# The output bank of the attentions opened after the transposes, and ScalarE's copies placed ahead of both exponentials

## The chip, the core and the metric

The kernel runs on one core of one Trainium2 chip. The metric is the device time of one execution in microseconds (us); lower is better. All engines of a core run side by side, each with its own queue of instructions, and wait for one another by counting semaphores. TensorE is "PE" in the rows (its weight loads are "PEld"), VectorE is "DVE", ScalarE "ACT", GpSimd "POOL", SyncE "SP".

## What is computed

The reference is two models one after the other on 512 tokens of width 1024: first two transformer layers with 16 extra meta tokens (`first_block`), then one hybrid layer with dilated attention and a state-space part (`second_block`). The change touches the attentions of the first block alone:

```python
def _diff_attention(q, k, v, lam, table, pos):          # layer 0, 4 heads, called A here
    s = einsum(qb, k) * scale + bias
    p = softmax(s)
    attn = p[:, :, 0] - lam * p[:, :, 1]
    return einsum(attn, v)                              # then an rms norm per head

def _gqa_dense(q, k, v):                                # layer 0, 8 heads, called B here
    return einsum(softmax(einsum(qb, k) * scale), v)

def _window_gqa(q, k, v, sinks, table):                 # layer 1, 16 heads, called C here
    s = where(visible, einsum(qb, kc) * scale + bias, NEG_INF)
    return einsum(softmax(concat([s, sink]))[..., :-1], vc)
```

All around them are matrix products in fp32, each done as three products of a high and a low part.

## The kernel before

The work of an attention is cut into *pairs*: one tile of 128 queries and two heads (or, in A, the two maps of one head). `A_PAIRS` holds 17, `B_PAIRS` 17 and `C_PAIRS` 32 of them; one of the 17 in A and in B holds the meta tokens' queries of all heads. A and B run as one list of 34 (`p.wide` is true, 528 keys), C as a list of 32 whose tiles repeat in rounds of four (273, 401, 401 and 273 keys).

Every engine walks the list in steps `s`, and each writes out its own order by hand:

- **TensorE** (`attend`, from L1101) does in step `s`: `turn(s - 4)`, which transposes a pair's probabilities (L1156, L1160 and L1162 in A and B, L1149 in C) into the PSUM tile `tps`, and in A and B the 16 meta columns into a bank of `ops_`; `values(s - 5)`, which multiplies the transposed blocks with the values into the same bank of `ops_` (L1180, L1186); then `scores(s)` (L1126). In some of B's pairs `turn` also transposes one or two finished outputs of A that a pair "carries" (L1164).
- **VectorE** does `outputs(s - 5)`, which empties the bank of `ops_` (L2471 in A; L2476 and L2480 in B and C); `tops(s)`, which adds the bias to the scores and finds the row minimum (L2443); `shares(s - 1)`, which divides by the sums (L2454 and L2457, or L2460 to L2462).
- **ScalarE** does the first head's exponential of pair `s - 1` (L1773), then `copies(s - 4)`, which brings the transposed blocks from PSUM to SBUF (L1791 and L1800 in A and B, L1783 and L1786 in C), then the second head's exponential. In A it also squares outputs (L1765); once, between A and B, it takes square roots (L1816), for which it loads another function table and then the one of the exponential again.
- **GpSimd** scales the first head's probabilities in B and C (L929) and A's outputs by their norm (L923).

`ops_` has two banks, taken in turn by `open_("o_")`, which waits (`o_stored`) until VectorE has emptied the bank two pairs back. `tps` is there once: a `turn` waits (`p_stored`) until ScalarE has copied the pair before. It also waits for VectorE's part of the probabilities (`probs`) and GpSimd's (`scaled`). In the kernel before, `turn` opens the bank as its first act, in C too, where `turn` writes nothing into it. The last transpose of a `turn` raises `p_full`, for which ScalarE's copies wait.

Of the kernel before, what the change touches and what calls it, by code (L numbers as in the profile page):

```python
# [28 lines left out]
P = 128  # L29
D_MODEL = 1024  # L30
SEQ = 512
N_META = 16
# [22 lines left out]
RING = LAG + 1  # L55
# [149 lines left out]
def transposed_blocks_program(nc, a, out):  # L205
# [80 lines left out]
    with ctx:  # L286
# [8 lines left out]
        ident = sb(ctx, "ident", [P, P])  # L295
# [22 lines left out]
        with ExitStack() as s:  # L318
            probs_1 = sb(s, "probs_1", [P, RING, 2, LEN])
# [131 lines left out]
        tps = [both[:, b, :] for b in range(2)]  # L451
# [210 lines left out]
        for i in range(8):  # L662
            for t in range(4):
                p = Pair()
                c0, p.nq = q_cols(t)
                lo, hi = max(t - 1, 0), min(t + 2, 4)
                n = (hi - lo) * P
# [274 lines left out]
        def _(pe):  # L942
# [3 lines left out]
            def open_(kind=""):  # L946
                b = take(T, kind)
                if T.due(f"{kind}stored{b}"):
                    pe.wait_ge(sems[f"{kind}stored{b}"], T.at(f"{kind}stored{b}"))
                return b  # L950
# [150 lines left out]
            def attend(pairs, metaT, fill, drain):  # L1101

                n = len(pairs)
                stored_0, probs_0, scaled_0, copied_0 = (
                    T.n.get(k, 0) for k in ("s_stored", "probs", "scaled", "p_stored"))

                def scores(s):
                    p = pairs[s]
                    if s and pairs[s - 1].differ and not p.differ:
                        T.saw("kswap_in", 5 * 16)  # L1110
                        pe.wait_ge(sems["kswap_in"], T.at("kswap_in"))
                        T.saw("vmeta_in", 32)
                        pe.wait_ge(sems["vmeta_in"], T.at("vmeta_in"))
                    free = 2 * s if p.wide else 2 * s - 2
                    if s == 0:
                        for kind in ("stored0", "stored1"):
                            pe.wait_ge(sems[kind], T.at(kind))
                    if free > 0:
                        pe.wait_ge(sems["s_stored"], stored_0 + free)
                    if p is A_METAS:  # L1120
                        T.saw("q_metas", 2)
                        pe.wait_ge(sems["q_metas"], T.at("q_metas"))
                    left = [sum(x[0] == o for x in p.products) for o in range(2)]
                    for o, rows, c, w, q, keys, first, last in p.products:
                        bank = flat[o][:, LEAD:] if p.wide else acc[s % 2][:, o, :]
                        ins = mm(bank[rows, c:c + w], q, keys, start=first, stop=last)  # L1126
                        left[o] -= 1
                        if not left[o]:
                            ins.then_inc(sems[f"s_full{o}"], T.up(f"s_full{o}"))

                def turn(s):
                    p = pairs[s]
                    if s == 0:
                        for kind in ("t_stored0", "t_stored1"):
                            pe.wait_ge(sems[kind], T.at(kind))
                    pe.wait_ge(sems["probs"], probs_0 + s + 1)
                    if not p.differ:
                        pe.wait_ge(sems["scaled"], scaled_0 + p.scaled)
                    if s:
                        pe.wait_ge(sems["p_stored"], copied_0 + s)  # L1140
                    p.b = open_("o_")
                    if not p.wide:
                        S = probs_1[:, s % RING]
                        columns = [S[:, o, c:c + P] for o in range(2) for c in p.tiles[o]] + [
                            S[:, o, 0:N_META] for o in range(2)]
                        for x, to in zip(columns, half_places(p)):
                            for r in range(2):
                                rows = slice(64 * r, 64 * r + 64)
                                ins = nc.tensor.transpose(tps[r][0:x.shape[1], to:to + 64], x[rows, :], ident[rows, rows])  # L1149
                        ins.then_inc(sems["p_full"], T.up("p_full"))  # L1150
                        return
                    unit = ident[0:p.nq, 0:p.nq]
                    _, which, to = p.turned_metas(ops_[p.b])
                    if p.joint:
                        both_heads = probs_1[0:p.nq, s % RING].rearrange("p o n -> p (o n)")
                        nc.tensor.transpose(to[:, 0, :], both_heads[:, SEQ:SEQ + 2 * N_META], unit)  # L1156
                    for o in (1,) if p.differ else (0, 1):
                        S = probs_1[0:p.nq, s % RING, o, :]
                        if not p.joint:
                            nc.tensor.transpose(to[:, o - which.start, :], S[:, p.meta:p.meta + N_META], unit)  # L1160
                        for k, c in enumerate(p.tiles[o]):
                            ins = nc.tensor.transpose(tps[o][:, k * P:k * P + p.nq], S[:, c:c + P], unit)  # L1162
                    for a, to in p.carried(ops_[p.b]):
                        ins = nc.tensor.transpose(to, a.dest, ident[:])  # L1164
                    ins.then_inc(sems["p_full"], T.up("p_full"))

                def values(s):
                    p = pairs[s]
                    pe.wait_ge(sems["p_stored"], copied_0 + s + 1)
                    b, last = p.b, len(p.tiles[0])  # L1170

                    def weights(o, k):
                        if k == last:
                            return metaT[:, s % 2, 0 if p.joint else o, :]
                        return probsT_1[:, s % 2, o, k, :] if p.wide else probsT_f[:, s % 2, o * last + k, :]

                    if p.differ:
                        for k in range(last + 1):
                            for rows, v in p.v:
                                ins = mm(ops_[b][rows, 0:v[k].shape[1]], weights(1, k)[:, rows], v[k],  # L1180
                                         start=k == 0, stop=k == last)
                    else:
                        for sums in (p.sums_of[n:n + 2] for n in range(0, len(p.sums_of), 2)):
                            for k in range(last + 1):
                                for o, rows, queries, to in sums:
                                    ins = mm(ops_[b][rows, to], p.v[o][k], weights(o, k)[:, queries],  # L1186
                                             start=k == 0, stop=k == last)
                    close(ins, b, "o_")

                for s in range(n + LAG + 1):  # L1190
                    if 0 <= s - LAG < n:
                        turn(s - LAG)
                    if 0 <= s - LAG - 1 < n:
                        values(s - LAG - 1)
                    if s < len(fill):
                        fill[s]()
                    if s < n:
                        scores(s)
                    if s == n:
                        pe.wait_ge(sems["s_stored"], stored_0 + 2 * n)  # L1200
                    if s >= n:
                        drain[s - n]()
                T.saw("s_stored", 2 * n)
                T.saw("probs", n)
                T.saw("scaled", pairs[-1].scaled)
                T.saw("p_stored", n)
# [393 lines left out]
            part, b = next_weights(), open_()  # L1600
# [15 lines left out]
        def _(act):  # L1616
# [141 lines left out]
            def attend(pairs, metaT):  # L1758
# [41 lines left out]
                    fn(dst, src, ACT.Copy).then_inc(sems["p_stored"], T.up("p_stored"))  # L1800

                for s in range(n + LAG):
                    if 0 <= s - 1 < n:
                        exponentials(s - 1, 0)
                    if 0 <= s - LAG < n:
                        copies(s - LAG)
                    if 0 <= s - 1 < n:
                        exponentials(s - 1, 1)
                    if s >= LAG + 2 and pairs[s - LAG - 2].differ:
                        squares_of(s - LAG - 2)  # L1810
                        if not pairs[s - LAG - 1].differ:
                            last_square = s
                    if last_square and s == last_square + 2:
                        T.saw("eps_rows")
                        act.wait_ge(sems["eps_rows"], T.at("eps_rows"))
                        fn(dens[:, 3], dens[:, 3], ACT.Sqrt, bias=zeros[:, 0:1], scale=1.0 / 128).then_inc(  # L1816
                            sems["head_norms"], T.up("head_norms"))
# [43 lines left out]
            b = others(T, "o_")  # L1861
# [1579 lines left out]
```

## Time and profile before

| | us |
|---|---|
| median of 3 runs | 2174.11 |
| lowest and highest | 2173.71, 2174.42 |
| the profiled execution | 2173.07 |
| its span in the trace | 2171.1 |
| TensorE busy in the span | 2143.0 (99%) |
| VectorE, ScalarE, GpSimd busy | 1094.1, 816.7, 875.7 |

The span runs from the first to the last instruction; some 2 us of the execution lie around it. A busy TensorE in these rows is not TensorE at its peak: matmuls are pipelined, each row's end is modelled, and a row often ends a little after the next one has begun. What can be read well are starts: the distance between two starts of the same operation, and who ended the idle time before one.

### The profile page before, as it was taken

Reading aid. Unit: us, or ns where it says so; the run is one execution under the profiler, and the core shown is the slowest. Engines: PE = TensorE matmul, PEld = TensorE weight load, DVE = VectorE, ACT = ScalarE, POOL = GpSimd, SP = SyncE. Lnnn points to the kernel's source line nnn. Section 1 sums busy time; section 2 is a strip of 40 time slices with the busy share of each in tenths; the row PEclk is TensorE's granted clock in tenths of the full one; section 3 lists DMA queues with packets and bytes.
Section 4 is the critical chain, followed back from the end, with each engine's and each line's share of the span. In section 5 each row is a group of like instructions: output and inputs, shape, how many; then the busy total and the mean of one; then the engine's idle time right before and its main releaser. Section 6 shows DMA issues by size and latency. Waiting matters only on the chain.

```text
span 2171.1 us, 33437 instructions
## 1 busy us (share of the span) xinstructions
PE 2143.0 (99%) x13227; PEld 1819.8 (84%) x13227; DVE 1094.1 (50%) x1677; ACT 816.7 (38%) x1358; POOL 875.7 (40%) x396
## 2 busy tenths in 40 slices
PE   8999999999999999999999999999999999999998
PEld 7987899999999767788888778888878788888886
DVE  5577655623633386430233379555664554443225
ACT  4348544213323384431243323344423432232224
POOL 2313533433433454444444433333334444444442
PEclk9999999999999999999999999999999999999999
DMA  6720145233432602333333375233223243332331
GB/s 162 173 57 2 36 131 157 88 88 117 126 95 83 199 2 66 91 97 92 93 97 94 94 161 160 66 93 85 82 83 91 75 124 89 97 96 84 94 103 60
DMA packets 375112, 210.73 MB, mean 97 GB/s; under 512 B 26463, under 2 KB 367552, under 8 KB 374096
## 3 DMA queue, kind: packets, MB, share of 16 engines
q1 hardware_dynamic: 364726, 192.60, 31.3%
q10 hardware_dynamic: 10266, 16.41, 2.8%
q8 instruction: 89, 1.46, 0.3%
q14 instruction: 31, 0.25, 0.0%
HBM read 196.96 MB, written 15.40 MB: 98 GB/s over the span
## 4 chain that ended last, share of the span: by engine, by line
issue 42%; PE 34%; POOL 19%; DVE 3%; ACT 1%; POOLq 0%; DVEq 0%; ACTq 0%
POOL w_lo L900 19%; PE acc L1038 8%; PE acc L1039 8%; PE acc L1040 8%; PE acc L1126 2%; PE ops L1186 2%; PE ops L1180 1%; PE tps L1162 1%; DVE probs L2443 1%; PE tps L1149 1%; PE acc L966 1%; POOL probs L929 1%; PE tps L1098 0%; PE acc L968 0%; PE acc L967 0%
## 5 line engine op out<-in xcount | busy, mean ns | idle before, releaser
L900 POOL TENSOR_TENSOR w_lo<-raw,w_hi 128x1024 fp32r<-128x1024 f32 x326 | 791.8, 2429 | 1166.6 <-ACT w_hi L1642 1156.6
L1642 ACT ACTIVATE w_hi<-raw 128x1024 fp32r<-128x1024 f32 x325 | 344.4, 1060 | 1028.9 <-PE acc L1040 1009.9
L1038 PE MATMUL acc<-hr_hi,w_hi 128*128 128x512 f32 x1056 | 421.8, 399 | 0.6 <-DVE qkv L3057 0.6
L1040 PE MATMUL acc<-hr_hi,w_lo 128*128 128x512 f32 x1056 | 417.8, 396 | 0.0
L1039 PE MATMUL acc<-hr_lo,w_hi 128*128 128x512 f32 x1056 | 417.7, 396 | 0.0
L1038 PE MATMUL acc<-hn_hi,w_hi 128*128 128x264 f32 (+1 forms) x872 | 256.9, 295 | 2.7 <-DVE hn_lo L2527 1.5
L1039 PE MATMUL acc<-hn_lo,w_hi 128*128 128x264 f32 (+1 forms) x872 | 253.4, 291 | 0.0
L1040 PE MATMUL acc<-hn_hi,w_lo 128*128 128x264 f32 (+1 forms) x872 | 253.3, 290 | 0.0
L1038 PEld LDWEIGHTS acc<-hr_hi,w_hi 128*128 128x128 f32 x1056 | 198.5, 188 | 49.3 <-issue 1.8
L1040 PEld LDWEIGHTS acc<-hr_hi,w_lo 128*128 128x128 f32 x1056 | 198.4, 188 | 47.8
L1039 PEld LDWEIGHTS acc<-hr_lo,w_hi 128*128 128x128 f32 x1056 | 198.6, 188 | 47.4 <-issue 0.7
L1038 PEld LDWEIGHTS acc<-hn_hi,w_hi 128*128 128x128 f32 x872 | 164.3, 188 | 6.9 <-DVE hn_lo L2527 1.4
L1039 PEld LDWEIGHTS acc<-hn_lo,w_hi 128*128 128x128 f32 x872 | 164.3, 188 | 2.6
L1040 PEld LDWEIGHTS acc<-hn_hi,w_lo 128*128 128x128 f32 x872 | 163.6, 188 | 2.4
L1038 PE MATMUL acc<-mid_hi,w_hi 128*128 128x264 f32 x512 | 146.8, 287 | 0.3 <-DVE hid L2906 0.3
L1039 PE MATMUL acc<-mid_lo,w_hi 128*128 128x264 f32 x512 | 146.2, 286 | 0.0
L1040 PE MATMUL acc<-mid_hi,w_lo 128*128 128x264 f32 x512 | 146.0, 285 | 0.0
L929 POOL TENSOR_SCALAR probs<-probs,stat 128x528 f32<-128x528 f32 (+2 forms) x49 | 73.6, 1501 | 102.2 <-DVE stat L2454 101.9
L1039 PE MATMUL acc<-mr_lo,w_hi 128*128 128x512 f32 x256 | 101.3, 396 | 0.0
L1040 PE MATMUL acc<-mr_hi,w_lo 128*128 128x512 f32 x256 | 101.3, 396 | 0.0
L1038 PE MATMUL acc<-mr_hi,w_hi 128*128 128x512 f32 x256 | 101.3, 396 | 0.0
L1773 ACT ACTIVATE probs<-probs,stat 128x528 f32<-128x528 f32 (+2 forms) x132 | 85.8, 651 | 39.6 <-DVE stat L2443 39.6
(470 smaller groups left out, 3755.5 us busy)
## 6 DMA issues: line engine op xcount, KB each, us to landing
raw<-in_w_up SPq DMA_DIRECT2D x64, 512.0 KB, 4.1
raw<-in_w_down SPq DMA_DIRECT2D x64, 512.0 KB, 3.9
raw<-in_w_in SPq DMA_DIRECT2D x56, 512.0 KB, 3.7
raw<-in_w_ffn_gate SPq DMA_DIRECT2D x22, 512.0 KB, 3.7
raw<-in_w_ffn_up SPq DMA_DIRECT2D x22, 512.0 KB, 3.7
raw<-in_w_in_even SPq DMA_DIRECT2D x18, 512.0 KB, 8.7
raw<-in_w_ffn_down SPq DMA_DIRECT2D x16, 512.0 KB, 4.0
raw<-in_w_in_odd SPq DMA_DIRECT2D x10, 512.0 KB, 5.5
```

Of the source, the lines that this page charges most:

```text
L900: nc.gpsimd.tensor_tensor(w_lo[:, part], raw[:, slot], w_hi[:, part].bitcast(F32), ALU.subtract).then_inc(sems["lo"], T.up("lo"))
L929: nc.gpsimd.tensor_scalar(S, S, st[:, 4:5], None, ALU.mult).then_inc(sems["scaled"], T.up("scaled"))
L966: mm(out, w_hi[:, part, k, :], x_hi, start=first, stop=False)
L1038: mm(out, w_hi[:, part, w0 + k, :], xh, start=s0, stop=False)
L1039: mm(out, w_hi[:, part, w0 + k, :], xl, start=False, stop=False)
L1040: ins = mm(out, w_lo[:, part, w0 + k, :], xh, start=False, stop=s1)
L1126: ins = mm(bank[rows, c:c + w], q, keys, start=first, stop=last)
L1149: ins = nc.tensor.transpose(tps[r][0:x.shape[1], to:to + 64], x[rows, :], ident[rows, rows])
L1162: ins = nc.tensor.transpose(tps[o][:, k * P:k * P + p.nq], S[:, c:c + P], unit)
L1186: ins = mm(ops_[b][rows, to], p.v[o][k], weights(o, k)[:, queries], start=k == 0, stop=k == last)
L1642: fn(w_hi[:, n % 2], raw[:, n % 4], ACT.Copy).then_inc(sems["hi"], T.up("hi"))
L1773: fn(S, S, ACT.Exp, bias=st[:, o:o + 1], scale=-1.0, accum_out=p.den(st, o)).then_inc(sems["exp"], T.up("exp"))
```

## The change

`turn` no longer opens the bank first. In A and B it issues the transposes into `tps`, then opens the bank, then transposes the meta columns and the carried outputs. In C it doesn't open the bank at all; `values` does. On ScalarE the copies stand ahead of both exponentials of the step. The other engines' order is the same.

```diff
@@ turn(s), TensorE
                     if s:
                         pe.wait_ge(sems["p_stored"], copied_0 + s)
-                    p.b = open_("o_")
                     if not p.wide:
...
-                    unit = ident[0:p.nq, 0:p.nq]
+                    unit, heads = ident[0:p.nq, 0:p.nq], (1,) if p.differ else (0, 1)
+                    for o in heads:
+                        for k, c in enumerate(p.tiles[o]):
+                            nc.tensor.transpose(tps[o][:, k * P:k * P + p.nq],
+                                                probs_1[0:p.nq, s % RING, o, c:c + P], unit)
+                    p.b = open_("o_")
                     _, which, to = p.turned_metas(ops_[p.b])
                     if p.joint:
                         both_heads = probs_1[0:p.nq, s % RING].rearrange("p o n -> p (o n)")
-                        nc.tensor.transpose(to[:, 0, :], both_heads[:, SEQ:SEQ + 2 * N_META], unit)
-                    for o in (1,) if p.differ else (0, 1):
-                        S = probs_1[0:p.nq, s % RING, o, :]
-                        if not p.joint:
-                            nc.tensor.transpose(to[:, o - which.start, :], S[:, p.meta:p.meta + N_META], unit)
-                        for k, c in enumerate(p.tiles[o]):
-                            ins = nc.tensor.transpose(tps[o][:, k * P:k * P + p.nq], S[:, c:c + P], unit)
+                        ins = nc.tensor.transpose(to[:, 0, :], both_heads[:, SEQ:SEQ + 2 * N_META], unit)
+                    else:
+                        for o in heads:
+                            ins = nc.tensor.transpose(to[:, o - which.start, :],
+                                                      probs_1[0:p.nq, s % RING, o, p.meta:p.meta + N_META], unit)
@@ values(s), TensorE
-                    b, last = p.b, len(p.tiles[0])
+                    b, last = p.b if p.wide else open_("o_"), len(p.tiles[0])
@@ the steps of ScalarE
-                    if 0 <= s - 1 < n:
-                        exponentials(s - 1, 0)
                     if 0 <= s - LAG < n:
                         copies(s - LAG)
                     if 0 <= s - 1 < n:
-                        exponentials(s - 1, 1)
+                        for o in range(2):
+                            exponentials(s - 1, o)
```

TensorE in A, one step, before (`tps<-ident,probs` are the four large transposes, `ops<-ident,probs` the meta columns; a row's waits are in brackets, and x4 counts equal instructions):

```order
L1160 MATMUL ops<-ident,probs 16x128 [waits o_stored0,p_stored,probs]
L1162 MATMUL tps<-ident,probs 128x128 x4
L1180 MATMUL ops<-vtok_e,probsT 128x128 [waits p_stored]
L1180 MATMUL ops<-vtok_e,probsT 128x128 x3
L1180 MATMUL ops<-vtok_e,metaT_e 128x128
```

The same step of the changed kernel:

```order
L1154 MATMUL tps<-ident,probs 128x128 [waits p_stored,probs]
L1154 MATMUL tps<-ident,probs 128x128 x3
L1163 MATMUL ops<-ident,probs 16x128 [waits o_stored0]
L1182 MATMUL ops<-vtok_e,probsT 128x128 [waits p_stored]
L1182 MATMUL ops<-vtok_e,probsT 128x128 x3
L1182 MATMUL ops<-vtok_e,metaT_e 128x128
```

The wait for the emptied bank moved behind the four large transposes; the meta transpose that needs the bank moved with it.

ScalarE between A and B, around the square roots (`dens<-dens`), before:

```order
L1816 ACT_TABLE_LOAD
L1816 ACTIVATE dens<-dens,zeros 128x20 [waits eps_rows]
L1773 ACT_TABLE_LOAD
L1773 ACTIVATE probs,stat<-probs,stat 128x528 [waits s_stored]
L1791 ACTIVATE metaT_e<-ops 32x128 [waits p_full]
L1800 ACTIVATE probsT<-tps 128x1024
L1773 ACTIVATE probs,stat<-probs,stat 128x528 [waits s_stored] x2
```

And in the changed kernel:

```order
L1817 ACT_TABLE_LOAD
L1817 ACTIVATE dens<-dens,zeros 128x20 [waits eps_rows]
L1793 ACTIVATE metaT_e<-ops 32x128 [waits p_full]
L1802 ACTIVATE probsT<-tps 128x1024
L1775 ACT_TABLE_LOAD
L1775 ACTIVATE probs,stat<-probs,stat 128x528 [waits s_stored] x2
```

The copies moved ahead of the second table load and of both exponentials.

TensorE in C, one step, before:

```order
L1149 MATMUL tps<-ident,probs 128x64 [waits p_stored,o_stored0,scaled,probs]
L1149 MATMUL tps<-ident,probs 128x64 x11
L1149 MATMUL tps<-ident,probs 16x64 x4
L1186 MATMUL ops<-probsT,vtok_o 64x128 [waits p_stored]
L1186 MATMUL ops<-probsT,vtok_o 64x128 x3
```

And in the changed kernel:

```order
L1148 MATMUL tps<-ident,probs 128x64 [waits p_stored,scaled,probs]
L1148 MATMUL tps<-ident,probs 128x64 x11
L1148 MATMUL tps<-ident,probs 16x64 x4
L1188 MATMUL ops<-probsT,vtok_o 64x128 [waits o_stored1,p_stored]
L1188 MATMUL ops<-probsT,vtok_o 64x128 x3
```

The wait for the bank moved from the first transpose of a pair to the first product of the pair before it in the list, whose bank is the other one.

## Rows read from the trace of the kernel before

**Rows 1.** Four stretches: start:end, length, then busy (x count) of PE, PEld, DVE, ACT, POOL.

```profile
142.94:191.93 48.99, 48.29 (x404) 38.09 (x403) 41.69 (x129) 39.12 (x125) 3.03 (x2) 1.00 0.01 1
191.93:253.23 61.30, 58.32 (x640) 47.31 (x639) 41.48 (x135) 47.15 (x115) 38.00 (x33) 1.00 0.01 2
754.80:822.78 67.98, 64.70 (x895) 43.01 (x896) 55.18 (x220) 58.20 (x170) 37.47 (x29) 1.00 0.01 2
260.00:740.00 480.00, 479.50 (x3848) 471.73 (x3847) 218.45 (x262) 157.38 (x207) 192.70 (x80) 0.99 0.43 124
```

**Rows 2.** TensorE in A, in order of time: start, us, operation, count, [idle before].

```profile
163.50 0.27 PE L1160 MATMUL ops<-ident,probs 128*16 128x128 f32 x1
163.61 0.60 PE L1162 MATMUL tps<-ident,probs 128*128 128x128 f32 x4
164.04 1.06 PE L1180 MATMUL ops<-vtok_e,probsT 128*128 128x128 f32 x8
...
170.25 0.27 PE L1160 MATMUL ops<-ident,probs 128*16 128x128 f32 x1
...
173.09 0.28 PE L1160 MATMUL ops<-ident,probs 128*16 128x128 f32 x1
```

**Rows 3.** VectorE in A, in order of time.

```profile
163.07 0.28 DVE L2471 COPY qkv_e<-ops 128x128 f32<-128x128 f32 x1
```

**Rows 4.** TensorE in B, in order of time: first transposes of three pairs.

```profile
210.72 0.27 PE L1156 MATMUL ops<-ident,probs 128*32 128x128 f32 x1 [1.73 <-ACT probsT L1800]
...
214.47 0.27 PE L1156 MATMUL ops<-ident,probs 128*32 128x128 f32 x1 [0.28 <-issue]
...
230.22 0.27 PE L1156 MATMUL ops<-ident,probs 128*32 128x128 f32 x1 [0.23 <-DVE mix_e_lo L2480]
```

**Rows 5.** ScalarE in B after the square roots, in order of time.

```profile
207.28 1.28 ACT L1773 ACT_TABLE_LOAD   x1
...
209.47 1.00 ACT L1800 ACTIVATE probsT<-tps 128x1024 f32<-128x1024 f32 x1
...
211.00 0.18 ACT L1773 ACTIVATION_READ_ACCUMULATOR probs<-probs,stat 128x1 f32 x1
```

**Rows 6.** GpSimd in B, in order of time.

```profile
212.77 1.60 POOL L929 TENSOR_SCALAR probs<-probs,stat 128x528 f32<-128x528 f32 x1
...
215.51 1.60 POOL L929 TENSOR_SCALAR probs<-probs,stat 128x528 f32<-128x528 f32 x1
```

**Rows 7.** VectorE in B, in order of time.

```profile
211.41 0.50 DVE L2457 TENSOR_SCALAR probs<-probs,stat 128x528 f32<-128x528 f32 x1
...
215.79 0.70 DVE L2457 TENSOR_SCALAR probs<-probs,stat 128x528 f32<-128x528 f32 x1
```

**Rows 8.** TensorE in C, in order of time.

```profile
754.80 0.70 PE L1149 MATMUL tps<-ident,probs 64*128 64x64 f32 x16 [0.87 <-ACT probsT L1786]
...
775.58 0.94 PE L1126 MATMUL acc<-keys_o,qkv_o 64*128 64x401 f32 x4
776.47 0.70 PE L1149 MATMUL tps<-ident,probs 64*128 64x64 f32 x16
...
779.22 0.57 PE L1149 MATMUL tps<-ident,probs 64*128 64x64 f32 x12 [0.15 <-POOL probs L929]
...
781.63 0.57 PE L1149 MATMUL tps<-ident,probs 64*128 64x64 f32 x12
```

**Rows 9.** ScalarE in C, in order of time.

```profile
777.29 0.63 ACT L1773 ACTIVATE probs<-probs,stat 128x401 f32<-128x401 f32 x1 [0.59 <-DVE stat L2443]
...
778.18 0.78 ACT L1786 ACTIVATE probsT<-tps 128x768 f32<-128x768 f32 x1
...
779.39 0.18 ACT L1773 ACTIVATION_READ_ACCUMULATOR probs<-probs,stat 128x1 f32 x1
```

**Rows 10.** VectorE in C, in order of time.

```profile
780.20 0.16 DVE L2454 RECIPROCAL stat<-stat 128x2 f32<-128x2 f32 x1
...
781.19 0.29 DVE L2480 TENSOR_TENSOR mix_o_lo<-ops,mix_o_hi 128x128 fp32r<-128x128 f32 x1
```

## The prediction

> **What bounds the kernel now.** I read the busy time of whole stretches first, then TensorE's rows in order of time inside the three attentions, and for each of its waits the rows of the engine that it waited for. The stretches [rows 1] show a kernel that TensorE bounds nearly everywhere: between the attentions it is busy for 479.50 of 480.00 us, at a granted clock of 0.99 (its 2.4 GHz level; the three attention stretches show 1.00). What TensorE saves in an attention should therefore reach the end, and the question is only how much it waits there. By the same rows its idle time is 48.99 - 48.29 = 0.70 us in A, 61.30 - 58.32 = 2.98 in B and 67.98 - 64.70 = 3.28 in C. That undercounts: when TensorE is not held up, a `turn` begins 0.06 before the row ahead of it ends (776.47 against 775.58 + 0.94 = 776.52 [rows 8]; 0.07 in most places). So each wait costs its gap plus about 0.07.
>
> *A.* A step without a wait takes 173.09 - 170.25 = 2.84 us [rows 2]. Most `turn`s wait, though: the one at 163.50 starts 0.15 after VectorE emptied the bank at 163.07 + 0.28 = 163.35 [rows 2, 3]. This is a loop over two steps: bank emptied, `turn`, values, scores, row minimum, shares, next bank emptied. Ten `turn`s of A wait in this way, so its loss is 0.70 + 10 x 0.07 = 1.4 us.
>
> *B.* Three kinds of wait [rows 4]. Four `turn`s in the second half wait 0.23 for VectorE to empty the bank, as the one at 230.22. One, at 210.72, waits 1.73 for ScalarE's copy: that copy (209.47 + 1.00 = 210.47) stood behind the second table load of 1.28 and an exponential [rows 5]. The next, at 214.47, waits 0.28 for GpSimd, whose multiply ended at 212.77 + 1.60 = 214.37 [rows 6].
>
> *C.* Three of the four `turn`s in a round wait about 0.15. The one at 781.63 goes by the bank, which VectorE left at 781.19 + 0.29 = 781.48 [rows 8, 10]. At 779.22 the bracket names GpSimd, but the multiply it ended then belongs to a pair three further on; what came last is ScalarE's copy, at 778.18 + 0.78 = 778.96 [rows 8, 9]. So in C both waits, for the bank and for the copy, stand close together, and removing one leaves the other.
>
> **The change part by part.** No instruction is added or dropped on any engine; only waits and order change. The wait for the bank costs nothing in itself when it is already met, as the free step of 2.84 shows, which holds the same waits.
>
> *Opening late in A.* The wait for the bank now stands behind four transposes, which cover 164.04 - 163.61 = 0.43 us [rows 2]. The waits that they must cover are a few tenths. What is next late is the copy of the pair before: ScalarE can start it as soon as the `turn` ends (163.61 + 0.60 = 164.21), two steps of work ahead of its use. I book the whole 1.4 us.
>
> *Opening late in B.* Eight transposes cover twice as much, so the four waits of 0.23 + 0.07 go: 1.2 us. Of B's idle time 2.98 - 1.73 - 0.28 - 4 x 0.23 = 0.05 remains; it lies at three other `turn`s, which with 0.07 each makes some 0.3 us that goes as well.
>
> *Copies first, between A and B.* The copies no longer stand behind the table load, so the wait of 1.73 at 210.72 goes. But it comes back one `turn` later. The multiply that ended at 214.37 hangs on A's norms, which VectorE finishes only after the shares that need the exponentials ended at 211.00 + 0.18 [rows 5, 6]. Between the roots and that point ScalarE does the same work in either order, so this chain is no earlier. It is even a little later, since the roots now follow exponentials that stand behind a block of copies: bounds 0 and one block, 1.00 + 0.16 us [rows 5]. I take 0.3, near the low end, because ScalarE has some idle time ahead of the roots. B as a whole: 1.2 + 0.3 - 0.3 = 1.2 us; with the other end of that bound 0.4.
>
> *Both edits in C.* The stretch holds 28 steps, seven rounds of four. Three waits in each: 21 x (0.15 + 0.07) = 4.6 us; the idle time of the stretch gives nearly the same, 3.28 + 21 x 0.07 = 4.75 [rows 1]. To this comes a part of the wait of 0.87 at 754.80 [rows 8], where a copy stood behind an exponential; the copy now goes ahead of it, which I put at 0.3 (bounds 0 and 0.87). I book 4.9.
>
> *What the copies' new place may cost in C.* The exponentials now wait behind a block of copies and, through it, for `p_full` of a `turn`. Before, the first exponential began at 777.29 and the second was read out at 779.39 + 0.18 = 779.57, with the copies between them [rows 9]. The `turn` for which these copies wait ends at 776.47 + 0.70 = 777.17 [rows 8], so in the new order ScalarE begins the same work 0.1 earlier and ends it at about the same time. VectorE needed the sums at 780.20 [rows 10]: 0.63 of room. It shrinks to 0.41 when TensorE and with it VectorE run 0.22 earlier in the step. That is enough, by a little. ScalarE's busy time of 58.20 us in C also stays under the 67.98 - 4.9 = 63 that are left [rows 1].
>
> *A rule weighed.* VectorE's scaling of a head takes 0.50 at 211.41, but 0.70 at 215.79, where GpSimd's multiply had been running since 215.51 [rows 6, 7]. A collision costs 0.20, and VectorE is idle for 61.30 - 41.48 = 19.8 us in B [rows 1], over a microsecond a step, so new collisions are hidden. The Trainium skill ("SBUF — State Buffer", section "SBUF: two separate sides") says that the port pair of VectorE and GpSimd is an exclusive lock and that the loser blocks for the whole instruction of the other. By that rule the scaling would have stood until 217.11; the row shows 0.20, and the row decides.
>
> **The sum.** 1.4 (A) + 1.2 (B) + 4.9 (C) = 7.5 us. Against the profiled execution of 2173.07 that is 2165.6, against the median of 2174.11, from which I forecast since it stands for three runs, 2166.6 us. Bounds of the parts: A 1.2 to 1.6, B 0.4 to 1.6, C 4.0 to 5.5, so 5.6 to 8.7 together: 2165.4 to 2168.5.
>
> **The rivals.**
> 1. *The copy takes the bank's place in C.* For: the two waits stand close together there, and one of three waits in a round already goes by the copy. Against: copies that go first are ready over a microsecond before the next `turn`. If ScalarE were still in its exponentials when `p_full` comes, a third of C's waits would stay and half of the rest: C gives 4.9 / 3 = 1.6, in all 1.4 + 1.2 + 1.6 = 4.2: 2169.9 us.
> 2. *Slower: the exponentials come too late.* Mechanism: ScalarE stands in its queue waiting for `p_full` while the scores of the next pair are already there; VectorE's shares, behind them its emptying of the bank and the row minimum that frees the scores, all slip. It decides from a delay of 0.41 us in C. A full block of copies, 0.26 + 0.78 = 1.04, would overrun by 0.63 in each of 32 steps. VectorE has (67.98 - 55.18) / 28 = 0.46 idle per step to give [rows 1], which leaves 0.17 more than the step before, 5.4 us, while A and B still gain 2.6: 2174.1 + 2.8 = 2176.9 us. Against it: the work above, by which ScalarE starts no later.
> 3. *Given back, or nothing.* TensorE could meet a wait after the attentions that the earlier finish only lengthens (weights not yet split by GpSimd). Then the time stays at about 2174 or up to 3 us below: 2171 to 2174. Against: no idle time to speak of between the attentions, and the work that prepares the weights restarts when the attentions end, so it moves along.
> 4. *The lock of the rule above.* GpSimd's multiply would hold VectorE for up to 1.3 us more in 16 pairs of B, 21 us against 19.8 idle: B loses its gain of 1.2, 2167.8 us. The row of 0.70 speaks against.
>
> **How the numbers follow.** Chances: the forecast 0.71, rival 1 0.12, rival 2 0.05, rival 3 0.09, rival 4 0.03. The predicted time is 2166.6. For the range I go below the sum's own bounds by half a microsecond, since the starting wait of 0.87 could go altogether, and above them to take in rival 1: 2164.8 to 2170.4. A measurement of this kernel can tell about 0.2% (4.3 us) from no change, so faster means under 2169.8: the forecast, rival 4 and half of rival 1 make 0.80; rival 3 and the other half make same 0.15; slower 0.05.
>
> **What would show it.** Right: in A all steps at 2.84; `turn`s in C that begin 0.07 before the scores' rows end, and a round of 67.98 / 7 - 3 x 0.22 = 9.05 us; the wait of 1.7 gone from B's L1156 row but 2 us in the next `turn`, ended by GpSimd. Wrong: VectorE's L2454 waiting for ScalarE in C (rival 2), TensorE's waits ended by the copy (rival 1), or new idle time of TensorE outside the attentions (rival 3).

## The result, and the profile after

| | before | after |
|---|---|---|
| median of 9 runs each, us | 2174.0 | 2163.0 |
| the profiled execution, us | 2173.07 | 2162.04 |
| its span, us | 2171.1 | 2160.1 |
| TensorE busy in the span, us | 2143.0 | 2135.1 |

The ratio of the changed kernel to the one before is 0.9955, with a 95% interval of 0.9945 to 0.9965: 9.8 us less, between 7.6 and 12.0. The direction was forecast. The size was not: 2163.0 lies below the range of 2164.8 to 2170.4, and the gain came from other places than the sum had it.

The four stretches of the changed kernel, cut at the same instructions as in [rows 1] (start:end, length, busy of PE, PEld, DVE, ACT, POOL, then the granted clock):

```profile
142.08:190.58 48.50, 48.50 (x404) 38.37 (x403) 41.67 (x129) 39.56 (x127) 3.08 (x2) 1.00 0.01 1
190.58:251.31 60.73, 58.51 (x640) 47.55 (x639) 41.23 (x135) 46.65 (x114) 38.20 (x33) 1.00 0.01 2
752.53:811.69 59.16, 59.16 (x895) 44.72 (x895) 52.07 (x222) 58.10 (x171) 37.50 (x29) 1.00 0.01 2
260.00:740.00 480.00, 479.51 (x3841) 471.37 (x3840) 217.11 (x259) 156.94 (x208) 194.19 (x80) 0.99 0.43 124
```

A gained 48.99 - 48.50 = 0.49 us (1.4 booked), B 61.30 - 60.73 = 0.57 (1.2 booked), C 67.98 - 59.16 = 8.82 and, ahead of the stretch, 0.35 of its first wait (0.87 before, 0.52 now): 9.2 (4.9 booked). TensorE is now busy in all of A and C. Together that is 10.2 us. The other 0.8 of the 11.0 between the two spans lies outside the attentions: the first scores of A come at 129.4 to 131.5 us in the twelve profiles of this case, whatever the kernel.

One round of C on TensorE, in order of time (to be held against [rows 8]):

```profile
779.15 0.94 PE L1126 MATMUL acc<-keys_o,qkv_o 64*128 64x401 f32 x4
779.93 0.64 PE L1148 MATMUL tps<-ident,probs 64*128 64x64 f32 x16
780.50 0.88 PE L1188 MATMUL ops<-probsT,vtok_o 128*64 128x128 f32 x12
...
782.31 0.52 PE L1148 MATMUL tps<-ident,probs 64*128 64x64 f32 x12
782.75 0.88 PE L1188 MATMUL ops<-probsT,vtok_o 128*64 128x128 f32 x12
...
784.34 0.52 PE L1148 MATMUL tps<-ident,probs 64*128 64x64 f32 x12
...
786.16 0.64 PE L1148 MATMUL tps<-ident,probs 64*128 64x64 f32 x16
...
788.32 0.64 PE L1148 MATMUL tps<-ident,probs 64*128 64x64 f32 x16
```

A round takes 788.32 - 779.93 = 8.39 us, not the 9.05 of the forecast (and 9.67 before). No `turn` has idle time ahead. And each begins 779.15 + 0.94 - 779.93 = 0.16 before the scores' row ends, not 0.07. The reason stands in the weight loads (PEld, one ahead of each product), which the prediction didn't read in C. Before, the loads of the two `turn`s at 776.47 and 779.22 [rows 8]:

```profile
776.43 0.55 PEld L1149 LDWEIGHTS tps<-ident,probs 64*128 64x128 f32 x16 [0.55 <-issue]
...
779.19 0.42 PEld L1149 LDWEIGHTS tps<-ident,probs 64*128 64x128 f32 x12 [0.77 <-issue]
```

And after, those of the `turn`s at 779.93 and 782.31:

```profile
779.63 0.76 PEld L1148 LDWEIGHTS tps<-ident,probs 64*128 64x128 f32 x16 [0.18 <-issue]
...
781.97 0.14 PEld L1148 LDWEIGHTS tps<-ident,probs 64*128 64x128 f32 x2
```

Before, the first load began 0.03 to 0.04 ahead of its transpose, in all 28 `turn`s of the stretch. After, it begins 0.30 and 0.34 ahead here and 0.23 in the other two `turn`s of the round, beside the scores. So every `turn` of C had been held, that is, had stood waiting for a semaphore: the one at 776.47 too, which I took for free. What held that one was the bank:

```profile
776.03 0.29 DVE L2480 TENSOR_TENSOR mix_o_lo<-ops,mix_o_hi 128x128 fp32r<-128x128 f32 x1
```

VectorE left the bank at 776.32, the load began 0.11 later. The `turn` at 781.63 has the same 0.11 to 0.12 between the bank (781.48 [rows 10]) and its load.

In B the wait of 1.73 at 210.72 [rows 4] is gone, and the next `turn` has this one:

```profile
213.54 1.06 PE L1154 MATMUL tps<-ident,probs 128*128 128x128 f32 x8 [2.22 <-POOL probs L929]
```

### The profile page after: what moved, and what is told of

Read it like the earlier page. It is cut to its first block, busy times and chain, and to the rows that moved or that the text cites. A ratio compares the mean times of both kernels' runs of the same rounds, so it can differ in the third digit from the quotient of the medians.

```text
span 2160.1 us, 33420 instructions
## 1 busy us (share of the span) xinstructions
PE 2135.1 (99%) x13227; PEld 1819.1 (84%) x13227; DVE 1090.5 (50%) x1677; ACT 815.8 (38%) x1358; POOL 876.7 (41%) x396
## 4 chain that ended last, share of the span: by engine, by line
issue 42%; PE 36%; POOL 19%; DVE 1%; ACT 1%; POOLq 0%; DVEq 0%; ACTq 0%
POOL w_lo L900 19%; PE acc L1038 8%; PE acc L1039 8%; PE acc L1040 8%; PE acc L1126 3%; PE ops L1188 2%; PE tps L1154 1%; PE ops L1182 1%; PE tps L1148 1%; PE acc L966 1%; PE acc L968 0%; PE acc L967 0%; PE tps L1098 0%; DVE a_n L2596 0%; POOLq L899 0%
## 5 line engine op out<-in xcount | busy, mean ns | idle before, releaser
L1038 PEld LDWEIGHTS acc<-mid_hi,w_hi 128*128 128x128 f32 x512 | 97.7, 191 | 0.5 <-DVE hid L2907 0.5
```

The costliest lines, as they stand in the source:

```text
L1038: mm(out, w_hi[:, part, w0 + k, :], xh, start=s0, stop=False)
```

## The experiments

Two theories stood at the start. *Held loads:* a `turn` that is held, however briefly, loses, besides the gap that the profile shows, the weight load that would run beside the scores. *Order:* the extra gain of C comes from one of the two edits alone. The first three kernels split the change, the next ones price its parts.

**The bank alone** (ScalarE as before):

```diff
-                    if 0 <= s - LAG < n:
-                        copies(s - LAG)
                     if 0 <= s - 1 < n:
-                        for o in range(2):
-                            exponentials(s - 1, o)
+                        exponentials(s - 1, 0)
+                    if 0 <= s - LAG < n:
+                        copies(s - LAG)
+                    if 0 <= s - 1 < n:
+                        exponentials(s - 1, 1)
```

> Only the bank opened late, in A, B and C; ScalarE keeps its order of before. Theory 1 (held loads): in C of before every turn was held, the one that I took for free too, and a held turn loses besides its gap the weight load that could have run beside the scores: 0.10 us at its start and 0.06 in its transposes. Without the bank the copies, which ended 0.23 to 0.33 us ahead of each turn's first weight load, hold the turns instead, so the loads still begin 0.03 ahead of the first transpose and a round takes 9.0 to 9.4 us (9.67 before, 8.40 with both edits). C gains 2 to 5 us, A and B about 1 to 1.4: 2168 to 2171 us against 2174. Theory 2 (the bank alone held C): loads 0.23 to 0.34 ahead as with both edits, a round of 8.40, 2164 us.

Measured: ratio 0.9968 (0.9952 to 0.9984), 7 us less (3.5 to 10.4). Rows of one `turn` of C, ScalarE's copy, the weight load and the transposes:

```profile
783.14 0.78 ACT L1788 ACTIVATE probsT<-tps 128x768 f32<-128x768 f32 x1
```

```profile
784.03 0.42 PEld L1148 LDWEIGHTS tps<-ident,probs 64*128 64x128 f32 x12 [0.80 <-DVE probs L2459]
```

```profile
774.72 0.58 PE L1148 MATMUL tps<-ident,probs 64*128 64x64 f32 x12 [0.19 <-POOL probs L929]
...
784.06 0.58 PE L1148 MATMUL tps<-ident,probs 64*128 64x64 f32 x12 [0.19 <-POOL probs L929]
```

The copy ended at 783.92, the load follows 0.11 later and 0.03 ahead of its transpose; the brackets name other engines, as they did in [rows 8]. A round takes 784.06 - 774.72 = 9.34. With the bank out of the way the copy held the `turn`s: all 28 loads of the stretch begin 0.11 after it. Cut as in [rows 1], A, B and C take 48.50, 60.44 and 65.75 us, 3.6 less than before; where the rest of the median's 7 us lies is not shown.

**The copies alone** (the bank opened first, as before; ScalarE as in the changed kernel):

> Only ScalarE's order changed; the bank is opened first as before, in A, B and C. Theory 1: the bank goes on holding all four turns of a round in C, 0.12 us after VectorE has emptied it; no weight load runs ahead; a round takes 9.3 to 9.67 us. A as before (51.3 us from its first turn), B as before or up to 0.4 longer, since only the place of the wait around the square roots changes: 2171 to 2174.5 us. Theory 2 (the copies' new place made the extra gain): a round of 8.4 to 8.7 us, 2165 to 2167.

Measured: ratio 1.0001 (0.9986 to 1.0015), no change. In C:

```profile
777.81 0.70 PE L1149 MATMUL tps<-ident,probs 64*128 64x64 f32 x16 [0.15 <-DVE mix_o_lo L2479]
...
785.16 0.57 PE L1149 MATMUL tps<-ident,probs 64*128 64x64 f32 x12 [0.24 <-DVE mix_o_lo L2479]
...
787.35 0.70 PE L1149 MATMUL tps<-ident,probs 64*128 64x64 f32 x16
```

A round takes 787.35 - 777.81 = 9.54. Now the bank holds all four `turn`s, each load 0.115 after VectorE's last row on it, while the copies had ended 0.5 to 1.0 earlier. Neither edit is worth much in C alone, 9.67 - 9.34 = 0.33 and 0.13 a round; together they give 1.28. B was 1.7 longer here (63.01 for 61.30, same cut), more than expected; its reason comes below.

**Both edits, in C only:**

> Both edits in C, neither in A and B. Theory 1: the round of C is 8.40 us as with the whole change, A and B take what they took before (51.3 and 61.3 us), so 9.2 us of the gain stay and about 1 goes: 2164 to 2166 us. Rival (C's extra gain came from the earlier or otherwise ordered end of B): a round of about 9.05 us, 2169.

Measured: ratio 0.9962 (0.9944 to 0.9981), 8.3 us less, median 2165.3. The round of C is 8.40, A and B take 48.99 and 61.32. Nearly all of the gain is C's.

**The price of a hold.** The changed kernel with one more wait, on TensorE's own scores:

```diff
                     if not p.wide:
+                        pe.wait_ge(sems["s_full1"], T.at("s_full1"))
```

> The changed kernel with one wait added in C: before each turn TensorE waits until its own scores just ahead are done; no other engine is touched. It prices a hold that is as short as one can be. Theory 1 (a held turn also loses the weight load that runs ahead): the turn's first load begins 0.03 ahead of its transpose, the turn starts about 0.1 after the scores' row end instead of 0.17 before it, and its transposes take 0.06 longer (0.63 and 0.50 to the values instead of 0.57 and 0.45): a round of 9.6 to 9.8 us instead of 8.40. Theory 2 (a hold costs only its gap): transposes as long as without it, a round of 9.2 to 9.5.

```profile
768.49 0.70 PE L1149 MATMUL tps<-ident,probs 64*128 64x64 f32 x16 [0.18 <-PE acc L1126]
769.13 0.88 PE L1189 MATMUL ops<-probsT,vtok_o 128*64 128x128 f32 x12
...
778.52 0.70 PE L1149 MATMUL tps<-ident,probs 64*128 64x64 f32 x16 [0.18 <-PE acc L1126]
```

The one run took 2174.69 us. A round takes 10.03 instead of 8.39, 0.41 a `turn`, and 28 x 0.41 = 11.5 on top of the changed kernel's 2163.0 is that time: the start comes 0.18 after the scores' row end instead of 0.17 before it (0.35), and the transposes take 769.13 - 768.49 = 0.64 to the values instead of 780.50 - 779.93 = 0.57 (0.06, by the finer starts in the trace). The profile shows only 0.18 of that 0.41 as idle time. Both parts of the first theory are there; the total is a little above what I expected.

**The halves swapped.** In C the transposes of rows 64 to 127 go ahead of those of rows 0 to 63:

```diff
-                            for r in range(2):
+                            for r in (1, 0):
```

> The changed kernel, but in C each pair of 64-row transposes takes rows 64 to 127 first and rows 0 to 63 second; the same instructions in number and size. The last score product ahead of a turn reads rows 64 to 127. Theory 1a (a load runs ahead only into rows that the product under way doesn't use): the turn's first weight load can no longer go ahead, it begins 0.03 before its transpose, the turn starts 0.07 before the end of the scores' row instead of 0.17 and its transposes take 0.06 more; a round of about 9.05 us, 4.5 us lost. Theory 1b (only a wait that is met late stops the load): nothing changes, a round of 8.40.

```profile
780.92 0.75 PEld L1148 LDWEIGHTS tps<-ident,probs 64*128 64x128 f32 x16 [0.19 <-issue]
```

```profile
781.20 0.65 PE L1148 MATMUL tps<-ident,probs 64*128 64x64 f32 x16
```

Nothing changed: the load 0.28 ahead, the round 8.40. Theory 1a has no support here, though the test is weaker than I thought: the two heads' scores, one on either half, run side by side to the end, so both halves were busy in either order.

**A's order.** In the changed kernel a step of A takes 2.90 without any wait, 0.06 more than the free step of 2.84 before [rows 2]:

```profile
162.40 0.66 PE L1154 MATMUL tps<-ident,probs 128*128 128x128 f32 x4
162.90 0.27 PE L1163 MATMUL ops<-ident,probs 128*16 128x128 f32 x1
163.00 1.06 PE L1182 MATMUL ops<-vtok_e,probsT 128*128 128x128 f32 x8
```

The five transposes take 163.00 - 162.40 = 0.60 to the values; before, 164.04 - 163.50 = 0.54 [rows 2]. The first load begins with its transpose:

```profile
162.40 0.42 PEld L1154 LDWEIGHTS tps<-ident,probs 128*128 128x128 f32 x4 [0.34 <-DVE probs L2463]
```

Nothing held it: the multiply that the bracket names belongs to a pair three further on, and the copy before it had ended at 161.05. (A load that is held begins 0.03 ahead in A too, as the one at 170.22 in the kernel before, for the transpose at 170.25 [rows 2].) The next kernel puts the narrow meta block first again, in the half of `tps` that A leaves idle, and opens the bank behind all five:

> The changed kernel, but in A the 16 meta columns are transposed first again, now into the half of tps that A leaves idle, so that the bank still needn't be open; the bank is opened after all five transposes. Theory: a turn's first weight load is exposed in A, and 16 columns load faster than 128; the first two transposes start 0.11 apart instead of 0.17, a step of A takes 2.84 instead of 2.90, so 17 steps gain 1.0 us: 2162 us or a span of about 2159. Rival (the 0.06 of each step is the price of the place of the wait, not of the first block's width): a step stays at 2.90.

```profile
161.75 0.28 PE L1154 MATMUL tps<-ident,probs 128*16 128x128 f32 x1
161.87 0.60 PE L1157 MATMUL tps<-ident,probs 128*128 128x128 f32 x4
162.30 1.06 PE L1189 MATMUL ops<-vtok_e,probsT 128*128 128x128 f32 x8
```

0.55 again, and steps of 2.85; A's stretch takes 47.67 instead of 48.50, 0.83 less over its 16 steps. The rival, the place of the wait, falls: the two starts on either side of that wait are 0.11 apart in both kernels, while the first two transposes start 0.17 apart with the wide block first and 0.11 with the narrow one. In A the first load didn't run ahead, so it stands open, and a block of 16 columns costs less there than one of 128.

**The same clock again?** B's steps differed between kernels with the same A and B, so the changed kernel was profiled a second time:

> The changed kernel once more, with one profile. In four other kernels with the same order of A and B (and in one with the old bank place) the 2.2 us wait of TensorE between A and B was followed by some 3 us at a granted clock of 0.5 to 0.6, and the step took 7.45 us instead of the 5.83 that the first profile of the changed kernel shows. Theory (the wait brings the lower clock, in most executions, and the first profile was an exception): this profile shows a step of 7.45 and a granted clock near 0.55 behind the wait, B's scores 59.9 us from first to last instead of 58.3. Rival (something in the other kernels did it): 5.83 and 1.00 again.

```profile
213.00:215.00 2.00, 0.08 (x2) 0.00 (x0) 1.93 (x8) 1.50 (x5) 1.99 (x2) 1.00 0.00 0
215.30:218.30 3.00, 3.00 (x18) 2.61 (x20) 0.19 (x1) 0.68 (x3) 3.00 (x4) 0.52 0.00 0
219.00:223.00 4.00, 4.00 (x49) 3.13 (x43) 2.50 (x8) 2.56 (x9) 3.83 (x5) 1.00 0.00 0
```

```profile
215.30 1.86 PE L1154 MATMUL tps<-ident,probs 128*128 128x128 f32 x8 [2.22 <-POOL probs L929]
```

Behind the wait of 2.22 TensorE runs for 3 us at a granted clock of 0.52, about its 1.2 GHz level; the eight transposes take 1.86 instead of 1.06, and the step, from scores to scores, 7.45 instead of 5.83. B as a whole (192.34 to 254.67) takes 62.33, 1.0 *more* than before. Of seven profiles with a wait of 2.2 to 2.8 us here, six have the low clock behind it (the first profile of the changed kernel is the seventh); the three with 1.5 to 1.7, the kernel before among them, stay at 1.00. What sets the seventh apart is not shown.

**An earlier reciprocal.** The changed kernel with VectorE's reciprocal of A's norms moved from the end of its step to a place ahead of the row minima:

> The changed kernel, and VectorE takes the reciprocal of A's norms ahead of that step's row minima instead of at the step's end; nothing else. By the traces so far GpSimd, and through it TensorE's longest wait of B, goes by that reciprocal. Expected: the wait shrinks from 2.2 us to about 0.9, the step from 5.83 (7.45 with the lower clock behind it) to about 4.5, and the granted clock stays at 1.00, since a wait of 1.7 in the kernel before left it there: 1.3 to 3 us less than the changed kernel, about 2160 to 2162 us. Rival (GpSimd goes by the sums of the exponentials, not by the norms): the wait stays 2.2 us, and the time at 2163.

```profile
209.07 1.09 PE L1154 MATMUL tps<-ident,probs 128*128 128x128 f32 x8
...
212.73 1.07 PE L1154 MATMUL tps<-ident,probs 128*128 128x128 f32 x8
```

```profile
208.99 0.61 POOL L923 TENSOR_SCALAR qkv_e<-qkv_e,dens 128x128 f32<-128x128 f32 x1 [3.21 <-DVE dens L2493]
209.57 1.61 POOL L929 TENSOR_SCALAR probs<-probs,stat 128x528 f32<-128x528 f32 x1
```

The wait is gone entirely: that multiply needs sums of an earlier pair than I thought, so 2.1 us go and the clock stays at 1.00. The step takes 3.75 (from the scores at 211.44 to those at 215.19), B as a whole 58.64 instead of 60.73. The ratio of 0.9941 (0.9920 to 0.9962) doesn't tell it from the changed kernel, and the profiled execution was no faster: in the second block, where nothing is changed, TensorE waited 5.3 us for VectorE and a DMA (0.9 in the changed kernel). VectorE had waited 9.09 there for that DMA, 5.53 in the changed kernel. TensorE's long wait shows in two of the twelve profiles, in different kernels; the kernel that gets there earliest, the last one below, doesn't have it.

**A faster version.** If a held or exposed load costs so much, A and B can be cut as C is. Their large transposes, and A's meta columns, in two halves of 64 rows, into the two banks of `tps`:

```diff
+                    columns = [S[:, o, c:c + P] for o in heads for c in p.tiles[o]]
...
+                    for at, x in enumerate(columns):
+                        for r in range(2):
+                            rows = slice(64 * r, 64 * r + 64)
+                            ins = nc.tensor.transpose(tps[r][0:x.shape[1], 64 * at:64 * at + 64], x[rows, :], ident[rows, rows])
```

> The changed kernel, with A's and B's large transposes (and A's meta columns) cut into two of 64 rows each, as C has them, the halves in two banks of tps. Twice as many transposes, each half as many columns through. By C's rows a column block in two halves takes 0.072 us (0.45 for six, 0.575 for eight), so A's five take 0.36 instead of 0.60 and B's eight with the joint meta columns 0.69 instead of 1.13. Theory 1c (a load runs ahead of products of the same row count, 64 after 64, and not 128 after 64): the turns of A and B show their first load 0.2 to 0.3 ahead and begin 0.17 before the scores' row end; steps of A 2.56, of B 2.93 and 3.15; A gains 5 us, B 8: about 2150 us. Theory 1d (only C's shorter products matter): loads still begin with their transposes, steps of A 2.66, of B 3.03: about 2152. Rival (VectorE, busy 2.5 us a step, becomes the bound of A): steps of A at 2.7 or more with waits ended by VectorE, 2155.

Measured: ratio 0.9918 (0.9902 to 0.9935), median 2156.2; the forecast of about 2150 was missed. A step of A on TensorE and its weight load:

```profile
166.07 1.16 PE L1126 MATMUL acc<-qkv_e 64*128 64x264 f32 x8
167.07 0.46 PE L1159 MATMUL tps<-ident,probs 64*128 64x64 f32 x10
167.46 1.16 PE L1190 MATMUL ops<-vtok_e,probsT 128*128 128x128 f32 x8
...
169.77 0.46 PE L1159 MATMUL tps<-ident,probs 64*128 64x64 f32 x10
```

```profile
166.85 0.50 PEld L1159 LDWEIGHTS tps<-ident,probs 64*128 64x128 f32 x10
```

The load now goes ahead in A, too, 0.22, and the `turn` begins 0.16 before the scores' row ends; B shows the same. So a 64-row load ran ahead of 64-row products, and a 128-row load did not. The steps are 2.70 and 3.04, not 2.56 and 2.93: the first product of the values is the one with an exposed load now, and its row went from 1.06 to 1.16. Besides, the wait of B behind the square roots had grown to 2.75, with a granted clock of 0.57 behind it (209 to 213 us) and a step of 7.25. The last kernel takes the early reciprocal as well:

> As the one before, and VectorE takes the reciprocal of A's norms ahead of that step's row minima instead of at the step's end. In the changed kernel the roots are there at 206.3 us, the reciprocal runs at 210.9, GpSimd waits for it with its first multiply, and TensorE's longest wait of B (2.2 us) ends with GpSimd. With the reciprocal at about 207.5 GpSimd is free when the exponentials' sums come (210.4), and its multiply ends 1.3 us earlier: the wait shrinks to about 0.9 us, 1.3 us less in all. Rival (the sums, not the norms, are last): the wait stays at 2.2.

Measured: ratio 0.9907 (0.9885 to 0.9929), median 2152.4, profiled span 2149.6. The wait is shorter than expected, another engine ends it now, and the clock stays at 1.00:

```profile
206.30 0.72 PE L1159 MATMUL tps<-ident,probs 64*128 64x64 f32 x16 [0.66 <-ACT probsT L1811]
```

A takes 45.28 us and B 53.78 between the same instructions as in [rows 1], C's round is 8.40. Its interval and that of the changed kernel (0.9945 to 0.9965) don't touch: it beats both kernels of the change. From the kernel with the halves alone the interval doesn't tell it apart.

## Why the prediction was right and wrong

- *What bounds the kernel.* Right: TensorE is busy for 479.51 of 480 us between the attentions as before, and the gain reached the end. Rival 3 fell.
- *The free `turn` (the first part, "when TensorE is not held up, a `turn` begins 0.06 before the row ahead of it ends").* **This step failed** for C. I took a `turn` that begins a little before the row ahead of it ends for one that isn't held. The `turn` at 776.47 was held as well, and the free overlap in C is 0.17. In A and B 0.07 was right, after the change too (162.40 against 161.31 + 1.16 = 162.47).
- *Both edits in C, 21 x (0.15 + 0.07) = 4.6.* The mechanism was right, both waits had to go, and the two kernels with one edit each show it (0.33 and 0.13 a round against 1.28). **The term was mis-sized**: 28 `turn`s were held, not 21, and a round lost 3 x 0.32 + 0.10 at its starts and 4 x 0.055 in its transposes, 1.28 instead of 0.66. Seven such rounds make 9.0, and the stretch gave 8.8, against 4.6. The first wait of C, booked with 0.3, shrank from 0.87 to 0.52: right.
- *"The wait for the bank costs nothing in itself", and A's whole 1.4.* The waits went, the ordinary steps of A are all 2.90. But moving the narrow meta block behind the wide ones costs 0.05 to 0.06 a step, 0.83 in the stretch, which I had at nothing. Without that cost, in the kernel with the narrow block first, A gained 48.99 - 47.67 = 1.32, nearly the 1.4 booked; with it 0.49.
- *B.* The chain around the square roots went as described, 2.22 ended by GpSimd. Missed: the new order's 0.05 a step (3.42 to 3.47), and the granted clock behind a wait that had grown to 2.2. So B gave 0.57 in one profile and -1.03 in the other.
- *The copies' new place in C.* Right, and rival 2 fell: the exponentials are not late, and VectorE's reciprocal in C follows without idle time:

```profile
781.23 0.08 DVE L2444 DVE_READ_ACCUMULATOR2_ANT stat<- 128x1 f32 x1
781.23 0.16 DVE L2455 RECIPROCAL stat<-stat 128x2 f32<-128x2 f32 x1
```

- *Rival 1.* It is what the bank alone does. Against it I had written that copies that go first are ready over a microsecond before the next `turn`; it is 0.4 to 0.6. In one `turn` of each round the copy still releases the load, 0.11 after its end, but 0.30 ahead of the transpose, in time.
- *Rival 4.* It fell: VectorE's scaling at 213.00, beside a multiply of GpSimd from 211.84 to 213.44, took 0.73.
- *The sum.* C was 4.3 too low (9.2 for 4.9), A and B together 1.5 too high (3.1 in the second profile). Another 0.8 came outside the attentions, where nothing was changed. The errors partly cancelled, by luck; the steps were further off than the total. The range missed for the same reason: its upper bound for C's gain was 5.5.

The Trainium skill ("TensorE: Matmul & The Clock Gate", Part 3, section "The mechanism") says that TensorE pulls a weight load ahead of products under way if it goes to other rows of the array, or into the background weight buffer, and a line later that loads overlap only when the row group differs. The loads of C at 779.63 and of the swapped kernel at 780.92 agree with the first statement, by its second clause; they ran beside scores on both halves, so the second, stricter one is not borne out here. Not every load went ahead so: that of A at 162.40 was not held and did not. With the first statement read beside C's load rows I would have asked why no load ran ahead before.

## What to carry to other kernels

To see whether TensorE is held, look at its weight loads, not at its idle time: a load that begins 0.03 ahead of its product, where others of its kind begin 0.2 to 0.3 ahead, has been waiting, even if the products' rows overlap. (One that begins with its product, as in A, is a different case: not held, and not pulled ahead.) Two waits that end close together have to go together; one alone gave a quarter or a tenth here. Where a load doesn't run ahead, put the narrowest block first. Cutting A's and B's transposes to the 64 rows of the scores ahead of them made their loads run ahead; products of equal row count next to each other are worth a try, though the runs don't isolate the row count.

## What the runs showed of the hardware

- A hold of TensorE that lets it start 0.18 after the row ahead costs 0.41 (10.03 against 8.39 for four), over twice the idle time that the profile shows.
- Weight loads of 64 rows ran 0.22 to 0.34 ahead of their products behind 64-row products; loads of 128 rows behind 64-row products did not, though nothing held them (162.40 in A). Whether the row count is the cause, or another thing that goes with it, no run tells apart.
- A wait of 2.2 to 2.8 us of TensorE was followed by 3 us at a granted clock near 0.55 in six of seven profiles, at a cost of 1.6 us (7.45 for 5.83); waits of 1.5 to 1.7 were not. In the second block the two waits of 5.3 had a granted clock of 0.50 behind them, and one of 2.13 in the last kernel (at 1261.70) had 1.00.
- From the last of the semaphores that it waited for to the load took 0.11 us. Where the copy was last but the wait for the bank still stood behind it, as at 779.19 before (copy ended 778.96 [rows 9]), it took 0.23.
